# Storing a turned 128 x 1024 tile of expert rows to DRAM by one transfer instead of four, with the transpose reading every fourth expert

## The chip, the cores and the metric

One core of one Trainium2 chip. The metric is the device time of one execution in microseconds (us), lower is better. Engines: TensorE (PE), VectorE (DVE), ScalarE (ACT), GpSimd (POOL), SyncE (SP, which here only issues transfers), and 16 DMA engines that carry every transfer.

## The reference, cut to what matters

Two blocks on 512 tokens of width 1024, all in float32. The first has a pooling mixer and a gated delta rule, and then a product-key expert layer; the second a state-space scan and an attention. The change concerns one operand of the expert layer:

```
u = jnp.take(expert_down, ei, axis=0)
act = jax.nn.gelu(jnp.einsum("btd,bthkd->bthk", xi, u), approximate=False)
vv = jnp.take(expert_up, ei, axis=0)
y  = jnp.einsum("bthk,bthkd->btd", gi * act, vv)
```

`expert_down` has 16384 rows (experts) of 1024 floats. Each token uses 8 x 16 of them.

## The kernel before, in words

All weights come in one stream of tiles of 128 x 1024 floats (512 KB), `in_stream`. SP loads them in their order into four slots `raw`; ACT rounds a tile to its high part (`split_high`, L221), DVE subtracts that to get the low part (`split_low`, L230; in some stages POOL), and PE multiplies with both (`mm_columns`, L245 to L247; `mm_rows`, L1573 to L1575). The raw slot is loaded again when both parts are made. There are two slots of parts, four in the expert stage, and PE's matmuls on a tile wait for its low part.

The expert layer computes three of four token tiles densely, over all 128 tiles of experts: a down tile, GELU, a gate, an up tile. The fourth token tile fetches its 128 rows per token by indirect DMA from POOL (`gather`, L1851), first rows of down and then rows of up. Down tiles lie in the stream with the model width on the partitions, so a row of one expert is not in one place. Hence the kernel makes its own copy of down, expert by expert, in a DRAM tensor `down_rows` of 16384 x 1024 floats, before the expert layer needs it. This is the class `Turner` (L251 to L290). For each of the 128 down tiles:

- `load` (L264): SP loads the tile once more, 512 KB, into one of two input tiles.
- `turn` (L267): DVE waits for that load, and for the store of the turn that last used the output tile (three turns ago, two in the last part of the delta rule); then one transpose of 32 x 32 blocks (L272). The input's columns are (c, expert), c being one of eight chunks of the width, and the expert was split as 32 e + i, i running inside the 32 x 32 block. The output's partition is 32 q + i (q a quarter of the chunk's 128 widths) and its columns are (e, c, i'), 4 x 256 floats. So the width is stored in the order (q, c, i'); `x_row`, with which the rows are multiplied, has that order too.
- `store` (L282): four transfers, one for each q, of 32 partitions x 4 x 256 floats, 128 KB, in pieces of 1 KB.
- `move` (L275): on SP, wait for the turn, load tile n + 2, store tile n. `landed` (L287) makes an engine wait for all stores.

The turns are dealt out by hand over five stages. On DVE they stand in the order of its own work: 22 in the stage of the convolution tiles (one after the four taps of a tile, L1302); 44 in the delta rule, which goes through four pairs of heads with six levels each (12, 12, 12 and 8 turns in the levels of a pair, L1367, with two output tiles in the last pair); 22 in the merge (L1551); 16 in the queries (L2202); 24 with the first 30 up tiles of the expert stage (L2593). SP issues the stream's tiles, the turner's loads and its stores in one queue (L706 to L750, L1492 to L1497, L1933 to L1938, L2409 to L2416); in the delta rule the loads of a level's turns go out before their stores. After a stage, the engines that reuse the turner's buffers wait by `landed`: DVE after the convolution (L1305) and before the pooling (L1388), ACT and POOL from pair to pair of the delta rule (L1093, L1210, L1221), SP before the loads of the last pair (L743), ACT after the merge and the queries (L1523, L2095), and POOL before the first gather (L2705).

Of the kernel before, what the change touches and what calls it, by code (L numbers as in the profile page):

```python
# [22 lines left out]
P = 128  # L23
D = 1024
S = 512
DC = D // P
# [224 lines left out]
class Turner:  # L251
# [15 lines left out]
    def turn(self, dve, n, tile, out, lag=3):  # L267
        dve.wait_ge(self.loaded[n % 2], 16 * (n // 2 + 1))
        if n >= lag:

            dve.wait_ge(self.stored[(n - lag) % 3], 64 * ((n - lag) // 3 + 1))
        dve.transpose(out[:, :].rearrange("p (e c i) -> p c e i", c=DC, i=32),  # L272
                      tile[:, :].rearrange("p (c e i) -> p c e i", c=DC, i=32)).then_inc(self.turned, 1)

    def move(self, sp, n, out, upto, tile):  # L275

# [3 lines left out]
        self.store(sp, n, out)  # L280

    def store(self, sp, n, out):  # L282
        for q in range(4):
            rows = self.rows[n * P:n * P + P, q * 256:q * 256 + 256].rearrange("(e i) j -> i e j", i=32)
            sp.dma_start(rows, out[32 * q:32 * q + 32, :].rearrange("p (e j) -> p e j", e=4)).then_inc(self.stored[n % 3], 16)

    def landed(self, eng, n):  # L287

        for k in range(3):
            eng.wait_ge(self.stored[k], 64 * ((n - k + 2) // 3))  # L290


def refine_root(dve, r, v, t, done, n):
# [1562 lines left out]
def peer_route(g):  # L1856
# [67 lines left out]
    with ExitStack() as stack:  # L1924
# [3 lines left out]
        with nc.Block() as block:  # L1928
# [17 lines left out]
            def _(pe):  # L1946
# [80 lines left out]
                for t in range(ND):  # L2027
                    turn(t)
                    for _ in range(AT_ONCE[t] * DC):
                        down_chunk()  # L2030
                    for q in range(PER_TILE):
                        multiply(t * PER_TILE + q)
                        for _ in range(spread_chunks(t, q)):
                            down_chunk()
# [325 lines left out]
def peer_experts(g, dt_ps, norm_weight, small, first_weight, rows_to):  # L2360
# [28 lines left out]
    with ExitStack() as stack:  # L2389
# [4 lines left out]
        with nc.Block() as block:  # L2394
# [154 lines left out]
            def _(dve):  # L2549
# [11 lines left out]
                def dot(k, op):  # L2561
                    landed(k, op)
                    rows = g.picked_rows[op % NB]
                    dve.scalar_tensor_tensor(out=rows[:, :], in0=rows[:, :], scalar=1.0, in1=x_row[:, :], op0=ALU.mult,  # L2564
                                             op1=ALU.mult,
                                             accum_out=dots[:, bass.ds(PER_LOOP * k + op, 1)]).then_inc(row_used, 1)

                def add_row(k, op):
                    landed(k, op)

                    dve.wait_ge(row_used, PER_LOOP * k + (op if op == ROWS_FROM else op - 1))
                    to = acc[:, op % 2, :]
                    dve.scalar_tensor_tensor(out=to, in0=g.picked_rows[op % NB][:, :],  # L2573
                                             scalar=shares[:, bass.ds(PER_LOOP * k + (op - PICKS), 1)], in1=to,
                                             op0=ALU.mult, op1=ALU.add).then_inc(row_used, 1)
# [296 lines left out]
def ssd(g, act_buf, v_buf):  # L2872
# [31 lines left out]
    with ExitStack() as stack:  # L2904
# [9 lines left out]
        with nc.Block() as block:  # L2914
# [5 lines left out]
            def _(pe):  # L2920
# [65 lines left out]
                v_tile(0, 0, BEFORE)  # L2986
                spread(0)
                turn(0)
                for q in range(SSD_GROUPS):
                    group(q)  # L2990
# [5 lines left out]
                for n in range(1, n_pairs):  # L2996
                    spread(n)
                    turn(n)
                    v_tile(n, 0, BEFORE)
                    output(n - 1)  # L3000
                    if n < n_pairs - 1:
                        v_tile(n, BEFORE, DC)
                        states(n, n // pairs)
                    else:

                        v_tile(n, BEFORE, MIDDLE)
                        states(n, n // pairs)
                        v_tile(n, MIDDLE, DC)
# [599 lines left out]
```

## Time and profile before

| | |
|---|---|
| median of 3 runs | 2871.36 us (2870.03 to 9207.98) |
| the profiled execution | 2860.97 us |
| its span, first to last instruction | 2859.3 us |
| mean granted clock of PE | 0.975 |
| busy: PE, DVE, ACT, POOL | 2679.5, 1895.9, 1112.2, 892.0 us |
| DMA | 569.90 MB in 250560 packets, 199 GB/s over the span |

Busy time is that of instructions in execution. The rows further down come from the one profiled execution; their times are counted from the start of the span. A row of windows gives a stretch and its length, the busy time and count of PE's matmuls, PE's weight loads, DVE, ACT and POOL, then PE's granted clock, the DMA share and GB/s. A row of a DMA queue gives packets, MB and the time that the packets took as a share of 16 engines; an issue row gives a count, KB each and the median from issue to landing. A row of one line of code gives the count, the shortest, median and longest duration in ns, and the first and last start. A DMA share of 1.0 means that the packets' times fill all 16 engines; as a packet's time can overlap the next one's a little, it can be somewhat above 1.

### The profile page before, as it was taken

What the parts mean: (1) busy time and instruction counts of PE and PEld (TensorE: products, weight loads), DVE (VectorE), ACT (ScalarE), POOL (GpSimd) and SP (SyncE); (2) the same over time, 40 slices, a digit from 0 to 9 for tenths busy, and PEclk for the clock granted to TensorE, in tenths of its full rate; (3) what the DMA queues carried; (4) which work ended last, traced back from release to release, by engine and by line L of the source; (5) the groups of instructions that cost most, each with busy time, mean ns of one, the idle gap of its engine ahead of it and who ended that gap; (6) DMA issues with size and microseconds to landing.
All of it is one profiled execution on the core that took longest, in us unless ns stands there. A gap on an engine that the chain in (4) does not pass through costs nothing. (4 is left out here: it accounts for less than half of the span.)

```text
span 2859.3 us, 39142 instructions
## 1 busy us (share of the span) xinstructions
PE 2679.5 (94%) x13559; PEld 2258.2 (79%) x13559; DVE 1895.9 (66%) x3320; ACT 1112.2 (39%) x1670; POOL 892.0 (31%) x772
## 2 busy tenths in 40 slices
PE   7998889999899988989999999999979999999998
PEld 5677777687789887778999999999957777766887
DVE  6785555565698896767777777787845763454334
ACT  4443334333335775333333333333343433454222
POOL 2012245100246875024444544554410220033000
PEclk9999999999999999999999999999989999999999
DMA  5766654396473446999999989999813112201332
GB/s 189 224 188 199 199 173 137 115 328 215 157 241 122 167 163 216 378 343 355 317 311 316 325 298 314 315 317 315 286 67 96 52 45 82 74 1 52 96 97 88
DMA packets 250560, 569.90 MB, mean 199 GB/s; under 512 B 23600, under 2 KB 138416, under 8 KB 248752
## 3 DMA queue, kind: packets, MB, share of 16 engines
q1 hardware_dynamic: 208400, 406.72, 43.0%
q0 software_dynamic: 36864, 134.23, 13.3%
q10 hardware_dynamic: 5152, 27.11, 2.5%
q8 instruction: 79, 1.29, 0.2%
q14 instruction: 65, 0.53, 0.1%
HBM read 468.89 MB, written 99.09 MB: 199 GB/s over the span
## 5 line engine op out<-in xcount | busy, mean ns | idle before, releaser
L230 DVE TENSOR_TENSOR split<-raw,split 128x1024 fp32r<-128x1024 f32 x364 | 445.6, 1224 | 509.0 <-ACT split L221 508.9
L221 ACT ACTIVATE split<-raw 128x1024 fp32r<-128x1024 f32 x424 | 447.4, 1056 | 769.3 <-PE up L1575 206.2
L1573 PE MATMUL up<-split,weight_high 128*128 128x512 f32 x768 | 301.3, 392 | 20.6 <-DVE weight_low L2555 13.9
L1575 PE MATMUL up<-split,weight_low 128*128 128x512 f32 x768 | 302.0, 393 | 0.0
L1574 PE MATMUL up<-split,weight_high 128*128 128x512 f32 x768 | 301.9, 393 | 0.0
L1851 POOL DMA_INDIRECT picked_rows<-down_rows,picked x128 | 186.4, 1456 | 314.4 <-DVE picked_rows L2564 172.9
L1851 POOL DMA_INDIRECT picked_rows<-in_stream,picked x128 | 204.1, 1594 | 207.1 <-DVE acc L2573 181.5
L230 POOL TENSOR_TENSOR split<-raw,split 128x1024 fp32r<-128x1024 f32 x60 | 153.5, 2558 | 326.3 <-ACT split L221 326.3
L272 DVE STREAM_TRANSPOSE turn<-turn 128x1024 f32<-128x1024 f32 x128 | 158.0, 1237 | 92.0 <-DMA turn<-in_stream 47.7
L1573 PEld LDWEIGHTS up<-split,weight_high 128*128 128x128 f32 x768 | 145.1, 189 | 52.7 <-issue 24.9
L1575 PEld LDWEIGHTS up<-split,weight_low 128*128 128x128 f32 x768 | 145.0, 189 | 30.7
L1574 PEld LDWEIGHTS up<-split,weight_high 128*128 128x128 f32 x768 | 145.1, 189 | 28.2
L2573 DVE SCALAR_TENSOR_TENSOR acc<-picked_rows,shares,acc 128x1024 f32<-128x1024 f32 x128 | 159.7, 1278 | 0.0
L2564 DVE SCALAR_TENSOR_TENSOR picked_rows<-picked_rows,x_row 128x1024 f32<-128x1024 f32 x128 | 152.7, 1220 | 9.4 <-DMA picked_rows<-down_rows,picked 9.4
L245 PE MATMUL query<-xh,split 128*128 128x384 f32 (+1 forms) x384 | 148.9, 388 | 5.1 <-PEq L132 4.5
L245 PE MATMUL proj<-xh,split 128*128 128x512 f32 x352 | 143.5, 408 | 10.7 <-PEq L132 8.0
L246 PE MATMUL proj<-xl,split 128*128 128x512 f32 x352 | 139.3, 396 | 0.0
L247 PE MATMUL proj<-xh,split 128*128 128x512 f32 x352 | 139.2, 395 | 0.0
L247 PE MATMUL query<-xh,split 128*128 128x384 f32 (+1 forms) x384 | 138.2, 360 | 0.0
L246 PE MATMUL query<-xl,split 128*128 128x384 f32 (+1 forms) x384 | 138.1, 360 | 0.0
L245 PE MATMUL down<-xh,split 128*128 128x384 f32 x384 | 128.9, 336 | 1.7 <-DVE split L230 1.7
L247 PE MATMUL dt<-xh,split 128*128 128x384 f32 x384 | 128.9, 336 | 0.0
(522 smaller groups left out, 6484.3 us busy)
## 6 DMA issues: line engine op xcount, KB each, us to landing
raw<-in_stream SPq DMA_DIRECT2D x440, 512.0 KB, 5.2
turn<-in_stream SPq DMA_DIRECT2D x128, 512.0 KB, 5.4
down_rows<-turn SPq DMA_DIRECT2D x512, 128.0 KB, 4.2
gates<-stage ACTq DMA_DIRECT2D x12, 2048.0 KB, 7.5
gate<-gates SPq DMA_DIRECT2D x30, 768.0 KB, 7.9
h<-in_x SPq DMA_DIRECT2D x4, 512.0 KB, 6.0
h<-in_x SPq DMA_DIRECT2D x1, 2048.0 KB, 8.5
h_saved<-h SPq DMA_DIRECT2D x1, 2048.0 KB, 7.6
```

What stands on the lines that cost most here:

```text
L221: act.activation(g.high[t % slots], g.raw[:, t % RAW, :], ACT.Copy).then_inc(g.high_split, 1)
L230: dve.tensor_tensor(g.low[t % slots], g.raw[:, t % RAW, :], g.high[t % slots], ALU.subtract).then_inc(g.low_split, 1)
L245: pe.matmul(out, hi[:, w], xh[:, c, 0:width], start=(c == 0), stop=False)
L246: pe.matmul(out, hi[:, w], xl[:, c, 0:width], start=False, stop=False)
L247: last = pe.matmul(out, lo[:, w], xh[:, c, 0:width], start=False, stop=(c == chunks - 1))
L272: dve.transpose(out[:, :].rearrange("p (e c i) -> p c e i", c=DC, i=32), tile[:, :].rearrange("p (c e i) -> p c e i", c=DC, i=32)).then_in ...
L1573: pe.matmul(bank, xh, hi[:, w], start=start, stop=False, skip_group_check=True)
L1574: pe.matmul(bank, xh, lo[:, w], start=False, stop=False, skip_group_check=True)
L1575: return pe.matmul(bank, xl, hi[:, w], start=False, stop=stop, skip_group_check=True)
L1851: pool.indirect_dma_start(g.picked_rows[k % NB][:, :], None, rows, bass.IndirectOffsetOnAxis(ap=numbers[:, pick:pick + 1], axis=0))\
L2564: dve.scalar_tensor_tensor(out=rows[:, :], in0=rows[:, :], scalar=1.0, in1=x_row[:, :], op0=ALU.mult, op1=ALU.mult, accum_out=dots[:, bass ...
L2573: dve.scalar_tensor_tensor(out=to, in0=g.picked_rows[op % NB][:, :], scalar=shares[:, bass.ds(PER_LOOP * k + (op - PICKS), 1)], in1=to, op ...
```

## The change

One transfer of the whole output tile, 4 x 128 x 256 floats, takes the place of four. For that the transpose numbers the experts of a tile differently: expert 4 i + e in place of 32 e + i, so that partition 32 q + i holds four neighbouring experts, and the pattern in DRAM can name them by one step. It reads its input with a step of four floats in place of one. The counts that are waited for go from 64 to 16 a tile.

```diff
@@ turn
-            dve.wait_ge(self.stored[(n - lag) % 3], 64 * ((n - lag) // 3 + 1))
+            dve.wait_ge(self.stored[(n - lag) % 3], 16 * ((n - lag) // 3 + 1))
         dve.transpose(out[:, :].rearrange("p (e c i) -> p c e i", c=DC, i=32),
-                      tile[:, :].rearrange("p (c e i) -> p c e i", c=DC, i=32)).then_inc(self.turned, 1)
+                      tile[:, :].rearrange("p (c i e) -> p c e i", c=DC, i=32)).then_inc(self.turned, 1)
@@ store
-        for q in range(4):
-            rows = self.rows[n * P:n * P + P, q * 256:q * 256 + 256].rearrange("(e i) j -> i e j", i=32)
-            sp.dma_start(rows, out[32 * q:32 * q + 32, :].rearrange("p (e j) -> p e j", e=4)).then_inc(self.stored[n % 3], 16)
+        rows = self.rows[n * P:n * P + P, :].rearrange("r (q j) -> q r j", q=4)
+        sp.dma_start(rows, out[:, :].rearrange("p (e j) -> p e j", e=4)).then_inc(self.stored[n % 3], 16)
@@ landed
-            eng.wait_ge(self.stored[k], 64 * ((n - k + 2) // 3))
+            eng.wait_ge(self.stored[k], 16 * ((n - k + 2) // 3))
```

## Rows read from the trace of the kernel before

**Rows 1.** The page's slices: PE's busy tenths, and the DMA engines'.

```profile
PE   7998889999899988989999999999979999999998
...
DMA  5766654396473446999999989999813112201332
```

**Rows 2.** Windows over the five stretches that turn tiles.

```profile
46.00:202.00 156.00, 148.13 (x591) 104.95 (x591) 127.26 (x165) 67.44 (x98) 0.93 (x1) 0.98 0.73 226
222.00:516.00 294.00, 258.24 (x1715) 221.57 (x1714) 153.23 (x212) 99.06 (x183) 114.34 (x114) 0.95 0.57 175
562.00:672.00 110.00, 110.00 (x484) 90.01 (x482) 71.33 (x73) 33.64 (x41) 0.00 (x0) 1.00 0.95 316
756.00:856.00 100.00, 98.04 (x499) 83.72 (x499) 95.39 (x518) 34.52 (x48) 42.57 (x48) 1.00 0.76 236
1134.00:1246.00 112.00, 103.23 (x445) 82.70 (x444) 78.83 (x97) 35.75 (x48) 0.00 (x0) 1.00 1.05 373
```

**Rows 3.** The page's groups and issues: transposes, the turner's loads and stores.

```profile
L272 DVE STREAM_TRANSPOSE turn<-turn 128x1024 f32<-128x1024 f32 x128 | 158.0, 1237 | 92.0 <-DMA turn<-in_stream 47.7
...
turn<-in_stream SPq DMA_DIRECT2D x128, 512.0 KB, 5.4
down_rows<-turn SPq DMA_DIRECT2D x512, 128.0 KB, 4.2
```

**Rows 4.** DMA view of 560 to 670, 1140 to 1245, 300 to 350 us.

```profile
q1 hardware_dynamic: 18740, 35.00, 94.8%
...
q1 hardware_dynamic: 27825, 39.17, 104.8%
...
gate<-gates SPq DMA_DIRECT2D x6, 768.0 KB, 7.6
...
q1 hardware_dynamic: 8111, 12.88, 83.0%
```

**Rows 5.** L272's turns: durations, first and last start in each stretch.

```profile
L272 DVE STREAM_TRANSPOSE turn<-turn x22: 1236/1237/1240, 45.9 to 188.8; 128x1024 f32<-128x1024 f32 x22
...
L272 DVE STREAM_TRANSPOSE turn<-turn x12: 1193/1245/1248, 223.4 to 265.2; 128x1024 f32<-128x1024 f32 x12
...
L272 DVE STREAM_TRANSPOSE turn<-turn x12: 1191/1245/1246, 382.4 to 422.9; 128x1024 f32<-128x1024 f32 x12
...
L272 DVE STREAM_TRANSPOSE turn<-turn x8: 1202/1237/1245, 461.6 to 496.9; 128x1024 f32<-128x1024 f32 x8
...
L272 DVE STREAM_TRANSPOSE turn<-turn x22: 1235/1237/1244, 566.8 to 666.6; 128x1024 f32<-128x1024 f32 x22
...
L272 DVE STREAM_TRANSPOSE turn<-turn x16: 1220/1226/1228, 759.2 to 854.8; 128x1024 f32<-128x1024 f32 x16
...
L272 DVE STREAM_TRANSPOSE turn<-turn x24: 1236/1245/1248, 1135.4 to 1243.8; 128x1024 f32<-128x1024 f32 x24
```

**Rows 6.** What VectorE waited for before L272: 222 to 516, 1134 to 1246.

```profile
  DMA down_rows<-turn: 43.7, 16
  DMA turn<-in_stream: 18.6, 10
...
  DMA turn<-in_stream: 29.2, 20
```

**Rows 7.** Timeline of SP, 230 to 262 us: start, duration, what.

```profile
234.56 5.29 SPq L285 DMA_DIRECT2D down_rows<-turn  x8
240.39 1.36 SPq L265 DMA_DIRECT2D turn<-in_stream  x2
```

**Rows 8.** L285 and L265, 222 to 516 us: from issue to landing.

```profile
DMA to landing us min/median/max: 2.0/3.7/6.4
...
DMA to landing us min/median/max: 3.5/5.1/6.9
```

**Rows 9.** Two small VectorE operations: a strided copy, and one float.

```profile
L1268 DVE COPY sum_c<-front x1: 179/179/179, 65.8 to 65.8; 128x32 f32<-128x32 f32 x1
...
L299 DVE TENSOR_SCALAR tmp<-tmp x16: 153/154/155, 7.8 to 2103.4; 128x1 f32<-128x1 f32 x16
```

## The prediction

> **What bounds the kernel now.** First the page's slices [rows 1]: TensorE (PE) is nine tenths busy or more nearly everywhere, so it sets the pace; the row under it gives the DMA engines, and the reader is to see that they reach nine tenths in places too. All turning lies in the first 1250 us. The five stretches in which tiles are turned, seen in windows [rows 2]: the convolution tiles (46 to 202), the delta rule (222 to 516), the merge (562 to 672), the queries (756 to 856) and the first expert tiles (1134 to 1246). PE is busy 148 of 156, 258 of 294, 110 of 110, 98 of 100 and 103 of 112 us; the DMA engines 0.73, 0.57, 0.95, 0.76 and 1.05 of the time. So PE is the bound with little room beside it: in the merge and with the experts the DMA engines are as full as PE. Then the groups and issues [rows 3]: 128 transposes of 1.24 us, 128 loads of 512 KB, 512 stores of 128 KB.
>
> **What the change removes.** 384 of the 512 store issues. In the delta rule eight stores take SP 5.29 us, 0.66 each, and two loads 1.36 [rows 7], so SP is freed of 3 x 0.66 = 2.0 us for each turned tile. This counts only where something waits for it: in the delta rule VectorE waits 43.7 us for stores and 18.6 for loads, with the experts 29.2 for loads [rows 6]. The bytes are the same, and so is the packet, 1 KB of one row. No wait is added; the counts waited for fall from 64 to 16 a tile.
>
> **What it changes in the store.** The side in DRAM was 32 x 4 x 256 and is 4 x 128 x 256: its outermost dimension has four entries, the quarter of the columns. Every transfer of this kernel that turns up here begins with 32 or 128 entries on both sides. That those use many engines can be read: a 512 KB load lands in 3.5 us at best, a 128 KB store in 2.0 [rows 8], and one engine moves some 21 KB a us (below), so four would need over 6 us for the load. A transfer beginning with four entries is not in the trace. Its bounds: if it is dealt over all 16 engines, 32 KB each; if it is dealt by whole entries of the outermost dimension, 128 KB on each of four engines and nothing on the other twelve. I take four engines: dealing by outermost entries explains the old stores (32 entries, two an engine) and needs no regrouping. The Trainium skill says so outright (DMA: Bandwidth & Descriptors, Why a DMA increments its semaphore by 16 and not by 1): the number of engines is the largest up to 16 that divides the slowest dimension of both sides, which here would be four, the lowest-numbered. By that rule the sum is the one below; with all sixteen it would be nothing.
>
> **The price on four engines.** The rate of one engine from the DMA view [rows 4]: in the merge, where one weight tile, one load and one store go by per turn, 35.0 MB in 94.8% of 110 us by 16 engines, 20.97 KB a us each. Higher with the experts, 39.17 MB in 104.8% of 105 us: 22.3. Lowest in a burst of the delta rule, 12.88 MB in 83.0% of 50 us: 19.4. With 20.97: a 512 KB load has 32 KB on each engine, 1.56 us; a store on four engines 128 KB, 6.25 us (before 1.56). SP's transfers stand in one line on each engine, so weight tiles and loads queue behind stores. Per turned tile the four engines then need 1.56 + 1.56 + 6.25 = 9.37 us, against 4.7 on all engines now.
>
> Turns now come 6.80 us apart in the convolution ((188.8 - 45.9) / 21), 4.75 in the merge, 6.37 in the queries (15 intervals), 4.71 with the experts (23) [rows 5]. All are under 9.37, so the four engines become the bound: three output tiles and four weight tiles are enough to keep them fed, and PE runs dry behind them.
> - convolution: (9.37 - 6.80) x 21 = 54 us
> - merge: (9.37 - 4.75) x 21 = 97
> - queries: (9.37 - 6.37) x 15 = 45
> - experts: a gate load of 768 KB every fourth tile [rows 4] adds 12 KB an engine, 0.59 us; (9.96 - 4.71) x 23 = 121
> - delta rule: bursts of 12 turns, 41.8 us from first to last, the third 40.5, then some 37 us without any [rows 5]. The first three find free outputs; the twelfth waits for the ninth store, ahead of which lie some 12 loads and weight tiles: 9 x 6.25 + 12 x 1.56 = 75 us. That is 33 more, three times 100. What is left of the stores, up to three (19 us), drains in the pause. The last eight turns have two outputs: 6 x 6.25 + 9 x 1.56 = 51.5 against 35.3, 16 more.
>
> Sum 433 us. It is this much because the stores sit on VectorE's, SP's and the weight stream's path at once: the transpose waits for the store of three turns ago, in VectorE's queue the split of the next weight tile (1.22 us) and the rest of its stage are behind it, and PE waits for that split.
>
> **The transpose.** It reads floats 16 bytes apart where it read 32 side by side. The nearest row is a copy of 32 floats, each 512 bytes from the next, out of PSUM: 179 ns, beside 154 for one float [rows 9], 0.8 ns an element, no more than the 1.2 of the transpose now. So the low end is nothing; for the high end I take a transpose twice as long, 1.24 us more. I take nothing for it, by that row. Under four slow engines either end is hidden by the store wait; if that cover is gone it counts (rival below). The Trainium skill speaks against the change here (SBUF — State Buffer, Door 1: The DMA port swizzle): SBUF is read in lines of 16 bytes and wants two hits in a line, which this stride never gives. Its result is the second rival; no run here shows it yet, as the copy above reads PSUM.
>
> The cheaper SP issue (2.0 us a turn) is worth nothing then, since the wait is on engines.
>
> The profiled execution took 2861.0 us (span 2859.3). 2861 + 433 = 3294. The runs' median, 2871.4, is 10.4 above it: 3304. With 22.3 KB a us the same sum gives 370, so 3241; with 19.4 it gives 516, so 3387.
>
> **Rivals.**
> 1. Sixteen engines after all, the transpose free. For it: nothing in the trace shows a transfer on four engines. Then DMA is as now, and SP's 2.0 us a turn shorten only waits for stores. Place: the delta rule, whose 43.7 us of store waits come from issues queued on SP. At best all go: 2871 - 44 = 2827; as the bursts are 0.83 full of DMA [rows 4], about half: 2850. It decides if the store lands within some 6 us on all engines. Against: the four entries. Chance 0.10.
> 2. Sixteen engines, the transpose twice as long. VectorE is busy 127 of 156, 153 of 294, 71 of 110, 95 of 100 and 79 of 112 us in the five stretches [rows 2]. 22 x 1.24 = 27 fits half into the first, 22 x 1.24 into the third; the queries have no room: 16 x 1.24 = 20; experts 24 x 1.24 = 30 of 33 free, some 5; in the delta rule 44 x 1.24 = 55, less the waits that it fills, some 30. Together 70: 2941. Chance 0.09.
> 3. Four engines that hinder each other. They read quarters 32 partitions apart, in step. If two readers share a way out of SBUF, the store takes between one and two times as long; half way, 9.4 us, makes 12.5 a turn: 120 + 220 + 163 + 92 + 193 = 788, so 3659. Against: a 128 KB store now reads only 32 partitions with many engines and lands in 2.0 us [rows 8]. The Trainium skill (the same page and section) has partitions 32 apart on one port. Chance 0.17.
>
> The forecast itself has 0.64. The range 3150 to 3680 holds it, its rates from 19.4 to 22.3 with room for stages that absorb a backlog, and rival 3; some 0.79. Faster by over 2% 0.03 and within 2% 0.08 come from rivals 1 and 2 (2% is about what a measurement tells from no change); slower 0.89.
>
> **What would show each step.** Four engines: the store lands in over 7 us (a 128 KB one 4.2 now), DMA share near 0.5 in the turning stretches while their turns are some 9.4 us apart, VectorE's turn waiting for stores in all five, and weight tiles landing late, with PE idle and its clock perhaps lower. The packets of the queue stay as many, 1 KB each. Transposes stay at 1.24 us if the stride is free. After 1650 us all is as before, only later. The prediction is wrong if the store lands in under 6 us, if turns are 5 to 7 us apart, or if the delta rule's pauses swallow its share.

## The result and the profile after

| | before | after |
|---|---|---|
| median | 2871.13 us (4 runs) | 3174.52 us (4 runs, 3167.56 to 3175.89) |
| profiled execution, span | 2860.97, 2859.3 us | 3173.43, 3171.7 us |
| mean granted clock of PE | 0.975 | 0.939 |

The ratio is 1.1055, 95% interval 1.1031 to 1.108: slower by 303 us, inside the range, 130 less than forecast. One of the four executions of before took 9207.98 us and is a slow one; the ratio goes by the others. The page of after, to be laid beside [rows 1] and [rows 3]; the first two lines are busy tenths in 40 slices:

```profile
PE   7976776797679899866599999999997999999998
...
DMA  4554334335525534565699999899982311200332
...
q1 hardware_dynamic: 200720, 406.69, 37.8%
...
L272 DVE STREAM_TRANSPOSE turn<-turn 128x1024 f32<-128x1024 f32 x128 | 257.4, 2013 | 333.7 <-DMA turn<-in_stream 236.2
...
turn<-in_stream SPq DMA_DIRECT2D x128, 512.0 KB, 7.7
down_rows<-turn SPq DMA_DIRECT2D x128, 512.0 KB
```

PE is down to six and seven tenths in much of the first half, and the DMA engines mostly to three to five, for the same 407 MB in the queue. The queue's packets say that fewer engines take part. Before there were 208400 (the page of before); now 7680 fewer. The data packets are as many, 512 of 1 KB a tile, and those that are missing are small: packets under 512 B fell from 23600 to 15921 on the page. If each engine that takes part in a store posts one small packet at its end, 512 stores x 16 engines were 8192, 128 stores x 4 engines are 512, and the difference is 7680, as counted; the same sum fits the runs with 2, 8 and 16 entries below. The transpose takes 2013 ns where it took 1237 [rows 3].

The transposes of each stretch, to be laid beside [rows 5]: shortest, median and longest duration in ns, first and last start.

```profile
L272 DVE STREAM_TRANSPOSE turn<-turn x22: 1989/2012/2035, 46.9 to 206.4; 128x1024 f32<-128x1024 f32 x22
...
L272 DVE STREAM_TRANSPOSE turn<-turn x12: 1978/2018/2074, 250.9 to 320.1; 128x1024 f32<-128x1024 f32 x12
...
L272 DVE STREAM_TRANSPOSE turn<-turn x12: 1981/2018/2109, 465.9 to 535.4; 128x1024 f32<-128x1024 f32 x12
...
L272 DVE STREAM_TRANSPOSE turn<-turn x8: 1989/2047/2094, 574.6 to 626.3; 128x1024 f32<-128x1024 f32 x8
...
L272 DVE STREAM_TRANSPOSE turn<-turn x22: 1979/1994/2042, 702.9 to 860.5; 128x1024 f32<-128x1024 f32 x22
...
L272 DVE STREAM_TRANSPOSE turn<-turn x16: 1990/2034/2055, 965.5 to 1081.0; 128x1024 f32<-128x1024 f32 x16
...
L272 DVE STREAM_TRANSPOSE turn<-turn x24: 1977/1986/2029, 1360.1 to 1548.4; 128x1024 f32<-128x1024 f32 x24
```

| stretch, first to last turn | before | after | more | predicted |
|---|---|---|---|---|
| convolution, 22 turns | 142.9 us | 159.5 | 17 | 54 |
| delta rule, three bursts of 12 | 41.8, 41.7, 40.5 | 69.2, 69.3, 69.5 | 84 | 100 |
| delta rule, last 8 | 35.3 | 51.7 | 16 | 16 |
| merge, 22 | 99.8 | 157.6 | 58 | 97 |
| queries, 16 | 95.6 | 115.5 | 20 | 45 |
| experts, 24 | 108.4 | 188.3 | 80 | 121 |

Together 275 us of the 312 by which the span grew. The other 37 lie nearly all between the stretches: 10 from the last turn of the convolution to the first of the delta rule (34.6 to 44.5), 7 before the merge, 12 before the queries, 8 after the last turn. In three of these gaps a wait shows that goes back to the last stores: VectorE's first operation of the delta rule waits 7.4 us for them and ACT's first output tile behind the merge 12.6, where neither waited before, and VectorE waits 17.7 us for the first gathered rows, 9.4 before. For the 7 before the merge none shows.

Windows over the stretches of after, the columns as in [rows 2]:

```profile
46.00:207.00 161.00, 139.89 (x532) 98.53 (x533) 132.50 (x146) 63.43 (x92) 0.00 (x0) 0.94 0.56 192
250.00:627.00 377.00, 266.21 (x1626) 228.41 (x1624) 179.32 (x203) 94.12 (x171) 111.05 (x112) 0.85 0.40 133
702.00:861.00 159.00, 117.53 (x468) 92.41 (x466) 80.60 (x65) 29.22 (x36) 0.00 (x0) 0.89 0.56 196
965.00:1082.00 117.00, 103.58 (x496) 84.89 (x494) 104.39 (x501) 33.84 (x47) 43.09 (x48) 0.97 0.55 192
1359.00:1550.00 191.00, 127.42 (x443) 96.89 (x442) 94.94 (x95) 35.45 (x48) 0.00 (x0) 0.86 0.61 213
```

In the merge PE, which had been busy 110 of 110 us, is busy 117.5 of 159, its granted clock 0.89 instead of 1.00: between tiles it now stands idle, and for part of the stretch it runs at the lower of its two levels, 1.2 GHz. DMA is at 0.56. No engine is full by its own row, and that is what a transfer on few DMA engines looks like in a mean over 16. Looked at closer, 32 us of the merge in slices of 0.8 us:

```profile
DMA  2286997222228799622222789952222289995222
GB/s 96 93 172 188 413 415 280 108 104 102 95 96 152 261 405 410 245 104 108 102 95 95 164 276 405 415 214 109 102 96 99 97 159 297 394 403 218 101 108 106
```

Tenths of two at 95 to 108 GB/s: four of 16 engines at some 25 KB a us each, for five or six slices, 4.5 us; then seven to nine tenths at up to 415 GB/s for the two loads of the turn. The SP queue in the same stretch (start, duration, what):

```profile
765.54 0.51 SPq L265 DMA_DIRECT2D turn<-in_stream  x1
766.09 0.54 SPq L284 DMA_DIRECT2D down_rows<-turn  x1
766.72 6.66 SPq L197 DMA_DIRECT2D raw<-in_stream  x1
773.42 0.44 SPq L265 DMA_DIRECT2D turn<-in_stream  x1
773.91 0.54 SPq L284 DMA_DIRECT2D down_rows<-turn  x1
```

The weight tile's issue behind a store holds SP for 6.66 us where its median in the merge was 0.35 before; the turner's load and the next store can only follow it. What VectorE waited for before its turns in the whole run and in the merge alone, and from issue to landing of the store (shortest, median, longest), beside [rows 6] and [rows 8]:

```profile
  DMA turn<-in_stream: 236.2, 72
  DMA down_rows<-turn: 96.9, 20
...
  DMA turn<-in_stream: 72.8, 19
...
DMA to landing us min/median/max: 5.0/7.5/11.6
```

All of the 96.9 us for stores lie in the delta rule. In the other four stretches the wait that ends last is the one for the turner's load, which comes late because its issue and its bytes stand behind the store. PE then waits for what VectorE does behind the turn. The waits of PE in the merge after (before there was none), with the experts after, and with the experts before:

```profile
PE merge L245 <- DVE split L230: 39.2, 11, 8.0
...
PE up L1572 <- DVE weight_low L2554: 62.6, 20, 6.1
...
PE up L1573 <- DVE weight_low L2555: 8.7, 6, 2.7
```

### The profile page after: what moved, and what is told of

The parts are those of the page before. It is cut to its first block and busy times, and to the rows that moved or that the text cites. A ratio compares the mean times of both kernels' runs of the same rounds, so it can differ in the third digit from the quotient of the medians.

```text
span 3171.7 us, 38758 instructions
## 1 busy us (share of the span) xinstructions
PE 2763.4 (87%) x13559; PEld 2311.5 (73%) x13559; DVE 1991.2 (63%) x3320; ACT 1111.6 (35%) x1670; POOL 894.4 (28%) x772
## 2 busy tenths in 40 slices
DMA packets 242878, 569.84 MB, mean 180 GB/s; under 512 B 15921, under 2 KB 130737, under 8 KB 241073
## 5 line engine op out<-in xcount | busy, mean ns | idle before, releaser
L272 DVE STREAM_TRANSPOSE turn<-turn 128x1024 f32<-128x1024 f32 x128 | 257.4, 2013 | 333.7 <-DMA turn<-in_stream 236.2
L1572 PE MATMUL up<-split,weight_high 128*128 128x512 f32 x768 | 312.3, 407 | 86.2 <-DVE weight_low L2554 79.7
L1573 PE MATMUL up<-split,weight_high 128*128 128x512 f32 x768 | 310.5, 404 | 0.0
L1574 PE MATMUL up<-split,weight_low 128*128 128x512 f32 x768 | 310.2, 404 | 0.0
L1572 PEld LDWEIGHTS up<-split,weight_high 128*128 128x128 f32 x768 | 150.6, 196 | 124.6 <-issue 95.2
L1573 PEld LDWEIGHTS up<-split,weight_high 128*128 128x128 f32 x768 | 150.9, 196 | 29.8
L2563 DVE SCALAR_TENSOR_TENSOR picked_rows<-picked_rows,x_row 128x1024 f32<-128x1024 f32 x128 | 152.7, 1220 | 17.7 <-DMA picked_rows<-down_rows,picked 17.7
L245 PE MATMUL front<-xh,split 128*128 128x512 f32 x280 | 120.8, 431 | 18.8 <-DVE split L230 16.7
L2495 ACT ACTIVATE weight_high<-weight 128x384 fp32r<-128x384 f32 x126 | 65.2, 517 | 190.0 <-DVE weight L2586 178.5
```

Of the source, the lines that this page charges most:

```text
L245: pe.matmul(out, hi[:, w], xh[:, c, 0:width], start=(c == 0), stop=False)
L1572: pe.matmul(bank, xh, hi[:, w], start=start, stop=False, skip_group_check=True)
L1573: pe.matmul(bank, xh, lo[:, w], start=False, stop=False, skip_group_check=True)
L1574: return pe.matmul(bank, xl, hi[:, w], start=False, stop=stop, skip_group_check=True)
```

## The experiments

Beside each is the kernel before on the same chip: 2868.28 us for the first four; 2867.09 for eight and two entries, the step of two and the output tile as it lies; 2864.52 for the step of eight. Each diff is against the kernel named.

**The transpose alone** (against before; the rows stand in the right order again, as they are named by 4 i + e):

```diff
-                      tile[:, :].rearrange("p (c e i) -> p c e i", c=DC, i=32)).then_inc(self.turned, 1)
+                      tile[:, :].rearrange("p (c i e) -> p c e i", c=DC, i=32)).then_inc(self.turned, 1)
...
-            rows = self.rows[n * P:n * P + P, q * 256:q * 256 + 256].rearrange("(e i) j -> i e j", i=32)
+            rows = self.rows[n * P:n * P + P, q * 256:q * 256 + 256].rearrange("(i e) j -> i e j", i=32)
```

> The transpose alone: it reads every fourth float as after the change, and the store is four transfers of 128 KB again, each on all engines. Theory (the time comes from a store that lies on four DMA engines): the transpose takes 2.01 us instead of 1.24, 98 us more of VectorE in all, and most of it fits beside PE; it shows in the queries (16 x 0.77 = 12 us) and partly in the delta rule, so 2880 to 2915 us, and stores land in about 4 us as before. Rival (the slower transpose holds everything up): near 3170 us, or at least 2871 + 98 = 2969.

2909.03 us, ratio 1.0142 (1.012 to 1.0165): 41 us. The transpose takes 2019 ns. The queries' 16 turns take 106.2 us in place of 95.6, the 22 of the convolution 148.6 in place of 142.9, the bursts of the delta rule 3 to 4.5 more each. So it costs less than half of its 128 x 0.78 = 100 us of VectorE time, and by itself it makes only 41 of the 303 us.

**The store alone** (against after; the rows of a tile then stand in another order, so the gathered rows are other experts'):

```diff
-                      tile[:, :].rearrange("p (c i e) -> p c e i", c=DC, i=32)).then_inc(self.turned, 1)
+                      tile[:, :].rearrange("p (c e i) -> p c e i", c=DC, i=32)).then_inc(self.turned, 1)
```

> The store alone: one transfer whose DRAM side begins with four entries, while the transpose reads neighbouring floats as before (the rows of the copy then stand in another order within a tile, so the gathered rows are those of other experts). Theory of the four engines: turns stay 7.5 to 8 us apart in the merge, 3120 to 3175 us. Rival (the transpose): 2830 to 2880 us, turns 4.8 us apart in the merge.

3163.49 us, ratio 1.103 (1.1002 to 1.1059); turns 7.53 us apart in the merge. Its interval overlaps that of the whole change, 1.1031 to 1.108: the slow store alone makes nearly all of the loss, and beside it the slow transpose is hidden. The medians differ by 11 us; by the two intervals it can be nothing, or some 20.

**One transfer with 16 entries outside** (against after; the pieces of a tile land in another order, so the gathered values are others, and the step from piece to piece in DRAM is 16 KB where it was 4):

```diff
-        rows = self.rows[n * P:n * P + P, :].rearrange("r (q j) -> q r j", q=4)
+        rows = self.rows[n * P:n * P + P, :].rearrange("(r w) j -> r (w j)", w=4).rearrange("r (q j) -> q r j", q=16)
```

> As after the change, one transfer of 512 KB in pieces of 1 KB, but its DRAM side is 16 x 32 x 256 in place of 4 x 128 x 256 (the pieces of a tile land in another order, so gathered rows are mixed ones). Theory of the four engines: 16 entries go over all 16 engines, the store lands in 3 to 5 us, turns 4.8 to 5.2 us apart in the merge, 2850 to 2910 us. Rival (one large transfer is worse than four small ones, since SP is held at the next issue until it is under way): as after the change, 3130 to 3175 us.

2894.58 us, ratio 1.0089 (1.0063 to 1.0115). Still one transfer of 512 KB in pieces of 1 KB with one issue, only dealt otherwise, and 280 us of the loss are gone. The store lands in 6.2 us (median), later than the 3 to 5 expected. The page's queue row (packets, MB, share of 16 engines) and the merge's turns:

```profile
q1 hardware_dynamic: 202256, 406.70, 42.3%
...
L272 DVE STREAM_TRANSPOSE turn<-turn x22: 1979/1994/2042, 588.4 to 691.8; 128x1024 f32<-128x1024 f32 x22
```

6144 packets fewer than before: 512 x 16 - 128 x 16. Turns are (691.8 - 588.4) / 21 = 4.92 us apart.

**The same with the transpose of before**, that is both edits together.

> One transfer whose DRAM side is 16 x 32 x 256, and the transpose of before: what a single issue is worth if nothing else changes (pieces land in another order within a tile). Theory: SP is free of 2 us a turn, VectorE's 44 us of waits for stores in the delta rule shrink, 2825 to 2865 us. Rival (a single transfer is the cause of the loss): over 3050 us. Second rival (SP's issue is worth nothing, since DMA is full in the bursts): 2866 to 2876 us.

2858.25 us, ratio 0.9977 (0.9958 to 0.9996). The single issue is worth 0.2%, 7 to 10 us, with an interval that nearly touches no change. VectorE still waits 42.1 us for stores (43.7 before), though the bursts of the delta rule are some 2 us shorter each (39.5, 39.0 and 39.1): so these waits hang on the full DMA engines and hardly on SP's issues. The forecast that they shrink missed.

**Eight entries and two** (against after; the pieces land in another order):

```diff
-        rows = self.rows[n * P:n * P + P, :].rearrange("r (q j) -> q r j", q=4)
+        rows = self.rows[n * P:n * P + P, :].rearrange("(r w) j -> r (w j)", w=2).rearrange("r (q j) -> q r j", q=8)
```

> As after the change, but the DRAM side is 8 x 64 x 256 (pieces of a tile land in another order, so gathered rows are mixed ones). Theory (a store is dealt by its outermost entries, and one engine moves some 26 KB a us): eight engines carry 64 + 32 = 96 KB a turn, 3.7 us, under the 4.7 us at which turns come, so 2890 to 2925 us, little over the run with 16 entries (2895); the packets of the SP queue are 201232 (eight completions a store). Rival (any count under 16 falls back to few engines, or the cost is of the pattern with large steps): 3000 us and more.

2953.48 us, ratio 1.0298 (1.0258 to 1.0338).

```diff
-        rows = self.rows[n * P:n * P + P, :].rearrange("r (q j) -> q r j", q=4)
+        rows = self.rows[n * P:n * P + P, :].rearrange("r (w j) -> (r w) j", w=2).rearrange("r (q j) -> q r j", q=2)
```

> As after the change, but the DRAM side is 2 x 256 x 256 (pieces of a tile land in another order). Theory: two engines carry 256 + 32 = 288 KB a turn, at 26 KB a us 11.1 us, turns 11 to 12 us apart in the merge, 3500 to 3750 us in all; 200464 packets in the SP queue. Rival (the loss is a fixed price of a store that SP must wait for, not the engines' bytes): near 3170 us, turns 7.5 to 8 us apart.

3809.89 us, ratio 1.328 (1.3214 to 1.3346). Both are above what was expected. The packet counts came out as forecast (first row of each fence below); the sums had left out a load: per turn an engine carries 32 KB of the weight tile, 32 of the turner's load and its part of the store, so 128 and 320 KB, not 96 and 288. The transposes of the merge, eight entries:

```profile
q1 hardware_dynamic: 201232, 406.69, 41.3%
...
L272 DVE STREAM_TRANSPOSE turn<-turn x22: 1978/1995/2032, 606.6 to 714.4; 128x1024 f32<-128x1024 f32 x22
```

Two entries, with 40 us of the merge in slices of 1 us:

```profile
q1 hardware_dynamic: 200464, 406.69, 31.4%
...
L272 DVE STREAM_TRANSPOSE turn<-turn x22: 1976/1986/2027, 1012.4 to 1272.5; 128x1024 f32<-128x1024 f32 x22
...
DMA  1111179951111111116798111111111669921111
GB/s 47 49 49 47 49 121 373 410 207 54 53 49 48 47 49 48 48 49 100 270 396 343 50 57 49 47 48 49 47 49 49 100 184 404 397 74 54 53 46 49
```

Now one tenth at 47 to 49 GB/s: two engines at 24 KB a us. Turns in the merge are 5.13, 7.50 and 12.39 us apart with 128, 192 and 320 KB on the fullest engine. From four to two engines 128 KB (131 thousand bytes) more took 4.89 us: one engine moves 26.8 KB a us by this difference (24 to 26 in the slices), and 192 KB at that rate are 7.3 of the 7.50 us. With eight engines 128 KB are 4.9 us, level with the 4.92 at which turns come with all 16. So in the merge the loss follows the bytes on the fullest engine, and a fixed price of the large transfer has fallen. It is not the whole account of eight entries: of the 59 us over 16 entries, 27 lie with the experts, where the gate loads make it 140 KB, 5.35 us by that rate and 5.74 measured, but 23 lie in the three long bursts of the delta rule, where 96 KB would be 3.7 us and turns come 4.6 apart, and what adds there is not shown. A rival, that the step in DRAM makes the loss and not the count of engines, would have the DMA engines busy and slow; the slices show one and two tenths busy, at 24 to 26 KB a us for each engine that works.

**The transpose with a step of two, and of eight** (against before; the blocks are cut from other columns, so the copy holds other values). The step of two; for eight, c is 4:

```diff
-        dve.transpose(out[:, :].rearrange("p (e c i) -> p c e i", c=DC, i=32),
-                      tile[:, :].rearrange("p (c e i) -> p c e i", c=DC, i=32)).then_inc(self.turned, 1)
+        dve.transpose(out[:, :].rearrange("p (e c i) -> p c e i", c=16, i=32),
+                      tile[:, :].rearrange("p (c i e) -> p c e i", c=16, i=32)).then_inc(self.turned, 1)
```

> The kernel before, with the transpose reading every second float (the 32 x 32 blocks are then cut from other columns, so the copy holds other values), stores of before. Theory (two floats fall in one line of 16 bytes, and that is enough for full speed): the transpose takes 1.24 us, 2860 to 2876 us. Rival (any step costs): 1.4 to 2.0 us, 2880 to 2915 us.

2872.07 us, ratio 1.0009 (0.9984 to 1.0034): no difference.

> The kernel before, with the transpose reading every eighth float (the 32 x 32 blocks are cut from other columns, so the copy holds other values), stores of before. Theory (a float costs more when it lies in another line of 16 bytes than the one read before it, and no more for a longer step): 2.01 us a transpose as with a step of four, near 2909 us. Rival (the price grows with the step): 2.4 us and more, 2930 us and more.

2915.34 us in its one execution, with 2864.52 beside it, also one. The durations of the 128 transposes, step two:

```profile
L272 DVE STREAM_TRANSPOSE turn<-turn x128: 1193/1239/1252, 46.3 to 1251.5; 128x1024 f32<-128x1024 f32 x128
```

and step eight:

```profile
L272 DVE STREAM_TRANSPOSE turn<-turn x128: 2005/2104/2255, 47.1 to 1292.1; 128x1024 f32<-128x1024 f32 x128
```

1.24, 2.01 and 2.10 us for steps of 2, 4 and 8 floats: what counts most is the step from two to four, where neighbouring reads no longer share 16 bytes.

**The output tile written as it lies** (against after, with the transpose of before; the copy in DRAM has another layout, so gathered rows are mixed ones):

```diff
-        rows = self.rows[n * P:n * P + P, :].rearrange("r (q j) -> q r j", q=4)
-        sp.dma_start(rows, out[:, :].rearrange("p (e j) -> p e j", e=4)).then_inc(self.stored[n % 3], 16)
+        sp.dma_start(self.rows[n * P:n * P + P, :], out[:, :]).then_inc(self.stored[n % 3], 16)
```

> The transpose of before, and one transfer that writes the output tile as it lies, 128 x 1024, in pieces of 4 KB on all engines (the copy in DRAM is then in another layout, so gathered rows are mixed ones): the most that a better store could give. Theory: like the run with 16 entries and step one (2858), as the DMA engines' time per byte is the same for 1 KB and 4 KB; 2845 to 2862 us. Rival (the 1 KB pieces cost DMA time that the experts' and the merge's stretches miss): 2800 to 2840 us.

2852.63 us, ratio 0.995 (0.9933 to 0.9967). Pieces of 4 KB give 14 us over before, against 10 for the 16 entries with 1 KB; the two intervals overlap, so no gain of the longer pieces is shown. A row of one expert is then in four places. The kernels here that keep the rows whole, the change and the slow transpose alone, are both slower than the one before.

## Why the prediction was right, and where it was off

- **The sum, 433 us for 303:** in the range by two errors against each other. One engine's rate was taken too slow, and other losses were taken too small or at nothing. With the rate that was measured, the forecast's own formulas give 206 us (below), so 3077, under the range's 3150.
- **PE and DMA full in the turning stretches, so that a longer store counts:** right. The loss lies in the five stretches and just behind them; from the last turn to the end the two runs differ by 8 us.
- **Four engines:** right, by the packet count, by slices at 100 GB/s, and by the runs with 2, 4, 8 and 16 entries. The Trainium skill (DMA: Bandwidth & Descriptors, Why a DMA increments its semaphore by 16 and not by 1) has only the engines in use post a completion; the trace agrees, 7680 packets fewer here, 6144 with 16 entries.
- **The wait:** half right. The prediction has the transpose wait for the store of three turns ago, and wanted that wait in all five stretches. It shows only in the delta rule. Elsewhere the transpose waits for its own load, 72.8 us in the merge and 93.5 with the experts, since SP is held 6.66 us by the weight tile's issue and the load stands behind the store on the four engines. What follows, PE waiting for VectorE's next split, is as told: 39.2 us in the merge.
- **The signs:** the store lands in 7.5 us (median), over the 7 asked for, but in 5.0 at best, under the 6 that was to refute four engines; both limits came from the slow rate. Turns are 7.5 to 8.2 us apart outside the delta rule, not 9.4. The queue's packets did not stay as many: 7680 fewer.
- **The rate of one engine, 20.97 KB a us:** this is the term that was mis-sized. It measured 26.8, so a turn of the merge needs 7.3 to 7.5 us and not 9.37. The prediction divided bytes by packet time in a stretch in which PE set the pace [rows 4]; a packet's time there may hold waiting too. A better figure stood in the trace of before, where the engines came nearest to their limit. The experts' stretch, 1180 to 1220 us, GB/s in slices of 1 us:

```profile
GB/s 374 412 429 395 377 357 349 326 379 393 375 411 418 398 359 398 406 364 362 387 374 363 345 375 351 351 259 351 323 321 359 385 395 389 388 409 338 285 357 389
```

  429 GB/s are 26.8 KB a us for each of 16. That is the best slice; the mean of the 40 us is 369, or 23.1 each. That 26.8 is the limit is known by the runs with four and two entries, not by this row alone. With that rate the forecast's own formulas give 11 us for the convolution, 54 for the merge, 14 for the queries, 71 for the experts and 56 for the delta rule, 206 together; the measured ones are 17, 58, 20, 80 and 100.
- **Delta rule, 116 us:** came near (100) because two errors cancel. At 26.8 KB a us the formula explains 56. The four engines are kept fed all the same, as the first burst shows, 255 to 320 us, GB/s in slices of 1.6 us:

```profile
GB/s 280 233 125 94 102 96 126 296 193 251 98 97 97 96 97 281 410 328 108 100 96 96 98 121 298 180 281 98 108 96 96 97 217 253 302 112 95 97 96 96
```

  It never falls below 94, four engines at 24 KB a us. The formula lets the burst's time begin with its first turn, but SP issues the first store 4.4 us later (250.9 and 255.3 us), and where the four work alone they move 24 to 26, not 26.8. These are two parts of the other 44 us; how all of it splits is open.
- **The waits behind the stretches:** `landed` was named with the kernel and costed at nothing in the prediction; the three waits that show (7.4, 12.6 and 8 more for the gathered rows) are most of the 37 us between the stretches.
- **The transpose at nothing:** wrong as a duration, right as a price. It takes 2.01 us and not 1.24; the copy out of PSUM [rows 9] was no guide for reads from SBUF. Under the slow store it is hidden, as forecast; alone it is 41 us, where the second rival had 70 (with 16 entries 2894.6, against the 2941 forecast for it). The Trainium skill (SBUF — State Buffer, Door 1: The DMA port swizzle) wants two hits in a line of 16 bytes; the durations at steps of 2, 4 and 8 agree, the price being 1.6 to 1.7 times here.
- **SP's 2.0 us a turn:** lost with four engines, and 7 to 10 us with 16; the first rival had 2850 for it, and 2858 was measured.
- **Rival 3, engines that hinder each other:** fell. The store lands in 5.0 us at best, 131 thousand bytes on an engine at 26 KB a us, no slower than the rate from two engines. No run here shows two engines that hinder each other by reading partitions 32 apart.

## What to carry to other kernels

Before merging transfers, look at the outermost dimension of the pattern in DRAM (the side in SBUF had 128 entries in all runs with few engines): with 2, 4, 8 and 16 entries as many DMA engines worked, and fewer engines carry more bytes each. The price is about the bytes on the fullest engine over some 26 KB a us, against the interval at which the rest of the kernel turns; in the profile it hides as a low mean DMA share beside long waits for DMA, and the number of packets tells it. For a rate, take the highest GB/s in fine slices of a stretch in which DMA is full, not bytes over the packets' time. And a transfer can cost by what it holds up: here mostly the load behind the store, not the store itself.

## What the runs showed of the hardware

- The issue of a weight tile on SP behind a store on four engines took 6.66 us (median in the merge, 0.35 before), and 12.0 to 12.4 us behind one on two, though the instruction waits for no semaphore: a DMA instruction can block its queue, and what is behind it.
- A transpose of 128 x 1024 floats takes 1.24 us with a read step of 1 or 2 floats, 2.01 with 4, 2.10 with 8.
- Pieces of 1 KB and of 4 KB made kernels of nearly the same time with all engines: 0.9977 (0.9958 to 0.9996) and 0.995 (0.9933 to 0.9967) of before.
